# Earlier pieces in the last head, and two b tiles split ahead of the last gate eviction

**Profiler page.** One profiled execution on the slowest core, in us unless ns is written; L12 is line 12 of the kernel. 1 busy time (PEld: TensorE's weight loads), 2 busy tenths in 40 slices (PEclk: granted clock), 3 DMA queues, 4 the chain that ended last, 5 costly groups with the idle time before them and its releaser, 6 DMA issues.

```text
span 3007.3 us, 42559 instructions
## 1 busy us (share of the span) xinstructions
PE 2902.4 (97%) x17559; PEld 2810.8 (93%) x17559; DVE 1476.3 (49%) x2456; ACT 630.7 (21%) x813; POOL 152.7 (5%) x259
## 2 busy tenths in 40 slices
PE   6899999999998999999999999999999999999996
PEld 4899999999987998998998998999899999999996
DVE  5133333333356865955954945753343333333335
ACT  4111111111124122122222133231121111111112
POOL 0000000000000803003003000000000000000000
PEclk9999999999999999999999999999999999999998
DMA  6322222222212122222222224223111111111111
GB/s 259 120 70 71 70 71 72 71 70 70 70 43 85 58 49 69 94 48 80 83 48 81 90 66 139 90 88 131 43 36 42 42 46 45 42 42 49 42 42 67
DMA packets 83120, 217.40 MB, mean 72 GB/s; under 512 B 28353, under 2 KB 28481, under 8 KB 82497
## 3 DMA queue, kind: packets, MB, share of 16 engines
q1 hardware_dynamic: 83000, 215.86, 21.8%
q10 hardware_dynamic: 8, 0.00, 0.0%
HBM read 184.03 MB, written 31.81 MB: 72 GB/s over the span
## 4 chain that ended last, share of the span: by engine, by line
PE 93%; DVE 4%; DVEq 1%; issue 1%; ACT 1%; DMA 0%; SPq 0%; ACTq 0%
PE slots L683 86%; PE bank_x L776 1%; PE bank_x L955 1%; PE bank_x L929 1%; DVE work L1397 1%; PE bank_y L932 0%; PE bank_x L919 0%; DVE w_lo L1361 0%; PE slots L870 0%; DVEq L1489 0%; PE bank_y L787 0%; PE bank_y L956 0%; PE bank_y L909 0%; DVE work L1404 0%; DVE work L1366 0%
## 5 line engine op out<-in xcount | busy, mean ns | idle before, releaser
L683 PE MATMUL slots<-u_hi,w_hi 128*128 128x364 f32 (+1 forms) x4032 | 918.1, 336 | 16.6 <-DVE w_lo L1361 6.9
L683 PE MATMUL slots<-u_lo,w_hi 128*128 128x364 f32 (+1 forms) x4032 | 892.3, 329 | 0.0
L683 PE MATMUL slots<-u_hi,w_lo 128*128 128x364 f32 (+1 forms) x4032 | 889.8, 329 | 0.0
L683 PEld LDWEIGHTS slots<-u_hi,w_hi 128*128 128x128 f32 x4032 | 695.0, 189 | 50.7 <-issue 42.8
L683 PEld LDWEIGHTS slots<-u_hi,w_lo 128*128 128x128 f32 x4032 | 702.7, 189 | 0.0
L683 PEld LDWEIGHTS slots<-u_lo,w_hi 128*128 128x128 f32 x4032 | 701.7, 189 | 0.0
L1361 DVE TENSOR_TENSOR w_lo<-w_raw,w_hi 128x1024 fp32r<-128x1024 f32 x220 | 269.5, 1226 | 451.0 <-ACT w_hi L1046 450.2
L1046 ACT ACTIVATE w_hi<-w_raw 128x1024 fp32r<-128x1024 f32 x220 | 232.0, 1055 | 756.9 <-PE slots L683 745.7
L1366 DVE SCALAR_TENSOR_TENSOR y<-glu,w_dw,y 128x1024 f32<-128x1024 f32 x240 | 302.1, 1300 | 10.0 <-issue 0.4
L1366 DVE SCALAR_TENSOR_TENSOR x<-slots,m_g,x 128x728 f32<-128x728 f32 x368 | 257.6, 742 | 0.0
L1501 DVE TENSOR_TENSOR work<-work,slots 128x1092 f32<-128x1092 f32 x44 | 56.9, 1292 | 402.5 <-PE slots L683 402.1
(11 more groups left out here) (263 smaller groups left out, 1693.6 us busy)
## 6 DMA issues: line engine op xcount, KB each, us to landing
w_raw<-w_units_dram SPq DMA_DIRECT2D x220, 512.0 KB, 3.5
ada<-ada_units_dram SPq DMA_DIRECT2D x64, 512.0 KB, 5.8
st<-state_dram SPq DMA_DIRECT2D x32, 257.0 KB, 4.6
C_s_out<-st SPq DMA_DIRECT2D x32, 257.0 KB, 5.0
x_keep<-x SPq DMA_DIRECT2D x1, 4368.0 KB, 12.4
ga_keep<-th SPq DMA_DIRECT2D x8, 546.0 KB, 5.7
gb_keep<-th SPq DMA_DIRECT2D x8, 546.0 KB, 5.5
th<-gb_keep SPq DMA_DIRECT2D x8, 546.0 KB, 4.6
```

Source lines behind the costliest of these rows:

```text
L683: last = pe.matmul(slots[:, s, g, 0:b - a], w_of(w), r[:, k, a:b], start=(k == 0 and q == 0), stop=(k == K - 1 and q == 2))
```

**Old kernel.**

| what | value |
|---|---|
| time, median of 3 runs | 3010.75 us (3010.55 to 3010.78) |
| the profiled execution | 3009.11 us, span 3007.3 us, granted TensorE clock 0.987 |
| TensorE matmul / weight load busy | 2902.4 us (97%) / 2810.8 us (93%) |
| VectorE / ScalarE / GpSimd busy | 1476.3 us (49%) / 630.7 us (21%) / 152.7 us (5%) |
| DMA | 217.40 MB, mean 72 GB/s |
| chain that ended last | PE 93%, DVE 4%, ACT 1% |

**Reference program.**

```python
u = rmsnorm(x) * (1 + sc2) + sh2
ca, cg, q, k, v, o, ga, gb, ip, fp = split(u @ w_in + b_in)
hm = headnorm(mlstm_chunkwise(q, k, v, ip, log_sigmoid(fp)))   # 4 heads of 256, chunks of 128
b_out = (sigmoid(o) * hm) @ w_mlstm_out                        # the b tiles times w_mlstm_out
z = sigmoid(ga) * a_out + sigmoid(gb) * b_out
x = x + g2 * (z @ w_out)
```

**Patch.** In the last head the pieces are spread over 46 k-steps in place of 52, so the last one comes six k-steps before the end of section b. ScalarE makes the high parts of the first two b tiles as soon as the last gate unit's matmuls are done, ahead of that unit's gate eviction and of the weight split that follows it. VectorE makes the low parts of the same two tiles ahead of its last weight split of the section.

```diff
--- before.py
+++ after.py
@@ -58,6 +58,7 @@
 AB = 4
 LEAD = 4
 UNITS_B = 7
+TRAIL = 6
 CARRIED_AT = (0, 6)
 QUADS = 4
 MIXER_UNIT = 66
@@ -359,7 +360,8 @@
         def pieces_at(h, n, k=None):
 
             own = PIECES[:len(PIECES) - carried(h)]
-            upto = lambda tiles: max(tiles - LEAD, 0) * len(own) // (UNITS_B * KT - LEAD)
+            span = UNITS_B * KT - LEAD - (TRAIL if h == H - 1 else 0)
+            upto = lambda tiles: min(max(tiles - LEAD, 0), span) * len(own) // span
             first, last = (n * KT, (n + 1) * KT) if k is None else (n * KT + k, n * KT + k + 1)
             return own[upto(first):upto(last)]
 
@@ -1184,6 +1186,13 @@
             act.drain()
             act.activation(rows[0:4, ROW_E, :], rows[0:4, ROW_E, :], ACT.Ln, bias=1.0).then_inc(rows_act, 1)
 
+            def b_high(k):
+                if k < 6:
+                    act.wait_ge(b_back[k], 16)
+                elif k == 6:
+                    act.wait_ge(x_free, xu.n)
+                act.activation(u_hi[:, k, :], b_tiles[k], ACT.Copy).then_inc(b_hi_done, 1)
+
             def gate_tile(n, bias):
 
                 s, done, _ = jobs.take_unit()
@@ -1289,6 +1298,10 @@
                             conv_gate(h + 1, n // 2)
                         continue
                     g, t = gate_of(h, n)
+                    if h == H - 1 and n == UNITS_B - 1:
+                        act.wait_ge(unit_done, jobs.unit(1))
+                        for k in range(2):
+                            b_high(k)
                     act.wait_ge(th_out[t], 16 * outs[t]())
                     gate_tile(th[:, t, :], bias_of(g // 4, 12 + g % 4))
                     outs[t].add()
@@ -1301,12 +1314,8 @@
                 section_b(h)
 
 
-            for k in range(KT):
-                if k < 6:
-                    act.wait_ge(b_back[k], 16)
-                elif k == 6:
-                    act.wait_ge(x_free, xu.n)
-                act.activation(u_hi[:, k, :], b_tiles[k], ACT.Copy).then_inc(b_hi_done, 1)
+            for k in range(2, KT):
+                b_high(k)
             split_high()
             split_high()
             for k in range(KT):
@@ -1877,7 +1886,8 @@
                             conv_value(h + 1, n // 2)
                     else:
                         jobs.take_unit()
-                split_low()
+                if conv:
+                    split_low()
 
             for h in range(H):
                 section_a(h)
@@ -1887,6 +1897,8 @@
             for k in range(KT):
                 dve.wait_ge(b_hi_done, k + 1)
                 dve.tensor_tensor(u_lo[:, k, :], b_tiles[k], u_hi[:, k, :].bitcast(F32), ALU.subtract).then_inc(b_ready, 1)
+                if k == 1:
+                    split_low()
 
             ysum, yss = a_tmp[:, 5], b_cur[:, 0]
             dve.drain()
```

**After the run.** About level: a run takes 0.25% more time than it did.

The changed kernel takes 3017.17 us (median of 19 runs) against 3009.93 us for the kernel before (19 runs beside it): ratio 1.0025, 95% interval 1.0018 to 1.0031. That is 7.2 us slower, outside the range that was forecast.

What follows compares the result with a forecast made beforehand. The prediction took TensorE (97% busy) to bound the span. It summed +2.3 us for the moved wait, 0 at the gap and perhaps 0.2 from denser pieces to 3013.2 us, range 3010.6 to 3015.4.

Steps and rivals of the forecast that it cites:

- The wait for the last closing moves and doesn't vanish, 2.3 us: Last head's last gate unit: the 2.12 us wait for normalised h moves into k-step 1, costing 2.3 us unhidden.
- The 0.2 us added for ScalarE's eviction and split in front of the square: Last gate unit: ScalarE's preceding eviction and split (1.17 + 1.05) stand before the needed square, adding 0.2 us by estimate.
- The gap before the paired product stays near 5.85 us: From TensorE's last gate-unit matmuls to the paired product over the b tiles: stays near 5.85 us, adding 0.
- The slow stretch behind the gap stays: Start of the paired product: slow matmuls, first group 1.25 us where 0.66 is usual, stay as before.
- Perhaps 0.2 us from denser pieces: Last head, where the pieces are spaced more densely: perhaps 0.2 us more time.
- The strongest way to the other side: Last head's end: six k-steps between closing and gap hide the moved wait, slow clock stretch shrinks; about 3009 us.

**Why the prediction was wrong, point by point.**

The measured outcome, 7.2 us slower where 2.5 were forecast, has two causes. The main one: the change makes TensorE wait 5.1 us more up to the paired product, which is the first pair of units over the b tiles (10.5 us against 5.4; 9.6 with the new spacing alone, 6.7 with the new order alone). The other: the schedule, then 4.6 us late, meets a lower clock behind the last norm, which costs 2.8 us more in its trace (granted clock 0.83 to 0.71 and 1.00 to 0.83 in two stretches of 10 us). With the last closing and two of VectorE's weight splits moved, so that of the three waits inside section b only 0.6 us was left, and nothing else changed, the kernel took 1.2 us more than before instead of 7.2 (ratio 1.0008, 0.9998 to 1.0017).

- "The wait for the last closing moves and doesn't vanish, 2.3 us": right. The closing still follows its update by one k-step; the wait was 2.12 us before and 2.14 after, now in the second k-step of the last unit. The 0.2 us added for ScalarE's eviction and split in front of the square did not show.
- "The gap before the paired product stays near 5.85 us": right. It was 5.7 us, with the low weight split as what ended it, as forecast. The closing's 0.4 us of transposes left it, so its idle time rose by 0.2 us. The b tiles split ahead fill the time that VectorE's late closing used to take. With the new order alone the wait total there rose by 1.3 us, with the new spacing alone the gap fell to 4.8 us.
- "The slow stretch behind the gap stays": it was shorter. The matmuls came back to 0.66 us per group 3.7 us after the restart instead of 5.5, and 0.6 us of the waits was made good. The runs point to chance and not to the change: with the handover of the kernel before, and only a delay put behind it, it lasted 3.6 us, and with the changed handover and the waits of section b taken away 5.2 us.
- "Perhaps 0.2 us from denser pieces": this step failed, by 2.6 us. It stood in the sum without any working, and the place of VectorE's weight splits did not come into it. That place is half of each unit's list of pieces, so new lists move it: in two units the 1.2 us split came to stand right behind a 3.0 us normalisation, and the next piece's release waited for both, 1.7 and 1.0 us. With the old spacing and the new order both waits were gone.
- Nothing in the sum spoke of what a later schedule meets behind the handover. Plain TensorE work of 4.5 us added to the kernel before, with no new wait, cost 7.5 us, and its trace shows the same low clock at the same two places. Its eight runs took 3015.59 to 3017.39 us; the 30 runs of the kernel before beside it ended at 3010.93 us at the latest. Put behind the handover the same work cost 6.6 us. So this part, 2.8 us in the trace of the change, belongs to the shift and not to the pieces. The Trainium skill, "TensorE: Matmul & The Clock Gate", section "What's actually happening", says that the monitor behind the clock runs free of the kernel, so that the point of return depends on where the work falls against it. The trace agrees that place in time matters: the same 1.95 us wait is followed by groups of 0.66 us in one kernel and of 1.11 us in the other. The chance from run to run that this suggests is there too: the 30 runs of the kernel before spread from 3004.01 to 3010.93 us, and in the first 140 us, where the kernels before and after run the same instructions, their traces show a granted clock of 0.94 and 0.89. So the size of this part in a single run is uncertain.
- The strongest way to the other side, "the moved wait gets hidden and the slow stretch shrinks, 3009 us": the wait was not hidden. When it was made so by a closing three k-steps later, and the weight splits were moved too, the kernel came to 3010.40 us beside 3009.23 us for the kernel before, and was no faster.

What stays open: what sets the boundaries of the slow stretches behind the norm, which shifts avoid them, and how the cost goes with the size of the shift. Doubled to 9.0 us, the added work cost 9.7 us (interval 6.3 to 14.4).

**What to carry to other kernels.**

When work of one engine is spread anew, redraw the other engines' orders that are derived from the same list: a weight split placed "halfway through the pieces" is moved by every change of spacing. A dependent piece that sat one k-step behind its producer waited 2.1 us in the old place and in the new one; moving the pair didn't help, more steps between the two did. And a few microseconds of delay may cost more than themselves in stretches further on: compare the granted clock stretch by stretch, and delay the kernel before by the same time, in several runs, before the rest is blamed on the change.

**What the runs showed of the hardware that was not expected.**

A shift alone changed how much low clock a later, untouched part met: 4.5 us of added busy TensorE cost 7.5 us, and the fastest of its eight runs was 6.4 us above the median of the kernel before. The wait of 1.95 us in the last FFN was followed by full speed in the kernel before and by groups of 0.81 to 1.11 us from 2220.31 to 2224.33 us in the changed one (1.2 GHz where a group takes 1.11). Ahead of each, TensorE had run at full speed for several microseconds (groups of 0.66 to 0.69 us). And kernels that run the same instructions up to the last head's section a stood up to 5 us apart in their traces there: the split that ScalarE starts at 1700.02 us in the kernel before came at 1695.05 us in one of the delayed kernels, ahead of its delay.
